# One decoder layer step on one core: the last expert pair written out as up, up, down, down, its weights loaded in that order, and w1 loaded as 32 KB per partition

## The chip, the cores and the metric

The kernel runs on one core of a Trainium2 chip. The metric is the device time of one execution in microseconds; lower is better. A core has five instruction streams: TensorE (PE; its weight loads are listed as PEld), VectorE (DVE), ScalarE (ACT), GpSimd (POOL) and SyncE (SP). In this kernel SP does nothing but wait for semaphores and issue DMAs, and the 16 DMA engines of the core carry them out.

## What is computed

One layer of a hybrid decoder for 320 tokens (256 of a prompt, 64 of samples), D = 1024, all in float32. A token mixer of three gated branches comes first; then a mixture of experts: every token goes to 4 of 32 experts, and every expert is a clamped SwiGLU with its own weights. The part that the change touches, cut from the reference:

```python
def expert_block(args):
    xb, e = args
    h = xb @ w1[e] + b1[e]                       # w1[e]: 1024 x 2048
    g = jnp.minimum(h[:, :D_FF], SWIGLU_LIMIT)
    lin = jnp.clip(h[:, D_FF:], -SWIGLU_LIMIT, SWIGLU_LIMIT)
    act = g * jax.nn.sigmoid(SWIGLU_ALPHA * g) * (lin + 1.0)
    return act @ w2[e] + b2[e]                   # w2[e]: 1024 x 1024
...
y_p = layer_norm(DN_ALPHA * y_p + f_p, ln2_g[l], ln2_b[l])
```

An expert's weights are 8 MB (w1) and 4 MB (w2), 384 MB for all 32; each is read from HBM once.

## The kernel before

The token mixer fills roughly the first quarter of the time. The rest is a loop over 16 pairs of experts (`pair` on PE, ACT and DVE). An expert takes at most 64 tokens in one pass; further passes run only if an expert has more, and in the profiled execution none does.

For expert e (`par` is 0 for the first of a pair and 1 for the second) PE does, in this order:

- up: 8 steps k, each 4 matmuls of 512 columns with one eighth of w1 (L1736). Step k begins, for even k, with a wait for the piece of w1 that holds k and k+1. At k = 4 the bias of the down product is written (L1731). In the first expert of a pair, the results of the pair before are spread back to the tokens by `combine_part`, one part after each of k = 1 to 4 and the fifth after the gather (L1695, L1698).
- gather for the next pair: `gather_rows` (L1371) and, in the second expert, `gather_turn` (L1681), which transposes the gathered rows. The second half of the turn comes after the second expert's down product.
- the activation is computed by DVE and ACT meanwhile; PE transposes it (`act_s`, L1752), in the second expert also the pick matrix (L1759), writes the next up product's bias (L1688), and waits until ACT has copied the turned activation (L804).
- down: 2 halves of 8 matmuls with w2 (L1779). Then ACT and DVE copy the 64 rows out of PSUM into `ypair`.

Weights come in pieces of 2 MB, 16 KB in each of 128 partitions. Six buffers (`big`) and a seventh (`spare`) hold them: four pieces of w1 (buffers 4, 5, 1, 2) and the first half of w2 (buffer 0) for every expert, and for the second half of w2 buffer 3 or `spare` in turn. SP issues in a fixed order, each load behind a wait: `others` loads the four w1 pieces and the first w2 half of an expert, and each waits until PE has freed that same buffer in the expert before (`slot_free` after k = 1, 3, 5 and after the first half of down; `up_done` after k = 7); `last` loads the second w2 half, as soon as the expert two before has finished (`y_done`). So the order on SP's queue is w1 (four pieces), w2 first half, then the second half of the next expert's w2, and so on. All of them run on one queue, in order.

After the last pair PE leaves the loop, loads the number of passes from SBUF into a register (`value_load`, L1798), branches over the code for further passes, waits for `ypair`, and spreads the last pair's results (`LAST_PARTS`); DVE adds them, normalises, and SP writes the result.

Of the kernel before, what the change touches and what calls it, by code (L numbers as in the profile page):

```python
# [109 lines left out]
def build(nc, a, o):  # L110

    ctx = ExitStack()
    with ctx:
# [15 lines left out]
        def small(name, shape, dt=F32):  # L129
# [75 lines left out]
        actT = at("actT", [P, 4, 2, CAP], rJ + 6144)  # L205
        pickT = at("pickT", [P, T], rJ + 8192)
# [54 lines left out]
        npass = small("npass", [1, 1], I32)  # L261
# [5 lines left out]
        spare_full = sem("spare_full")  # L267
        slot_free = sem("slot_free")
# [24 lines left out]
        lg_ready, ge_ready, mask_ready, ebias_ready, npass_ready = (sem(n) for n in (  # L293
            "lg_ready", "ge_ready", "mask_ready", "ebias_ready", "npass_ready"))
# [93 lines left out]
        UP_PARTS = [(GB, 0), (GB, 1), (LB, 0), (LB, 1)]  # L388
# [18 lines left out]
        def _(sp):  # L407
# [4 lines left out]
            for n, key in enumerate(slots):  # L412
# [8 lines left out]
                elif n == HR - 1:  # L421
# [4 lines left out]
                    sp.dma_start(wr[:, :, :].rearrange("p (j k) e -> p j k e", k=2),  # L426
                                 a["w_r"].rearrange("(j p k) e -> p j k e", p=P, k=2)).then_inc(const_in, 16)
# [44 lines left out]
            with sp.Fori(0, PAIRS - 2) as i:  # L472
# [9 lines left out]
            sp.wait_ge(npass_ready, 1)  # L482
            passes = sp.value_load(npass[0:1, 0:1], min_val=1, max_val=PASSES)
            with sp.If(passes > 1):
                with sp.Fori(1, passes) as q:
                    with sp.Fori(1, PAIRS + 1) as i:
                        for par in range(2):
                            others(q, 2 * i - 2 + par, par)
                            last(q, 2 * i - 2 + par, par)
# [15 lines left out]
        def _(pool):  # L505
# [77 lines left out]
            for i, w in enumerate(("ln1_g", "ln1_b")):  # L583
                pool.dma_start(gb1[:, i, :].rearrange("p (j k) -> p j k", k=2),
                               a[w].rearrange("(j p k) -> p j k", p=P, k=2)).then_inc(gb1_in, 16)
# [30 lines left out]
        def _(act):  # L616
# [202 lines left out]
            for i, to in enumerate((g2s, b2ln)):  # L819
                for h in range(2):  # L820
                    r = slice(64 * h, 64 * h + 64)
                    act.copy(to[r, :], ln2[r, i, HALF * h:HALF * h + HALF]).then_inc(norm2_ready, 1)
            pair(0, 0)
            with act.Fori(1, PAIRS) as i:
                pair(0, i)
            act.wait_ge(npass_ready, 1)
            passes = act.value_load(npass[0:1, 0:1], min_val=1, max_val=PASSES)
            with act.If(passes > 1):
                with act.Fori(1, passes) as q:
                    for h in range(2):  # L830
                        rows_gathered(q * (PAIRS + 1), h)
                    for h in range(2):
                        gathered(q * (PAIRS + 1), h)
                    with act.Fori(0, PAIRS) as i:
                        pair(q, i)
# [9 lines left out]
        def _(dve):  # L845
# [397 lines left out]
            def pair(q, i, first=False):  # L1243

                n = q * PAIRS + i
                dve.wait_ge(rows_done, 2 * (q * (PAIRS + 1) + i + 1))
                picks(i + 1)
# [6 lines left out]
                ins.then_inc(pickg_ready, 1)  # L1254
                if first:
# [11 lines left out]
                for par in range(2):  # L1267
                    e = 2 * n + par

                    dve.wait_ge(up_done, e + 1)  # L1270
                    dve.tensor_scalar(gm[:, :], ps[:, GB, :], SW_LIMIT, None, ALU.min).then_inc(gm_ready, 1)  # L1271
                    dve.tensor_scalar(lin[:, :], ps[:, LB, :], -SW_LIMIT, SW_LIMIT, ALU.max, ALU.min)\
                       .then_inc(lin_ready, 1)
                    dve.wait_ge(lin_ready, e + 1)
                    dve.wait_ge(sg_ready, e + 1)
                    dve.scalar_tensor_tensor(out=act_s[:, :], in0=lin[:, :], scalar=1.0, in1=sg[:, :],
                                             op0=ALU.add, op1=ALU.mult).then_inc(act_ready, 1)
# [15 lines left out]
            dve.tensor_scalar(npass[:, :], cmax[:, 1:2], 1.0, None, ALU.add).then_inc(npass_ready, 1)  # L1293
            dve.wait_ge(npass_ready, 1)
# [8 lines left out]
            with dve.Fori(1, PAIRS) as i:  # L1303
                pair(0, i)
            passes = dve.value_load(npass[0:1, 0:1], min_val=1, max_val=PASSES)
            with dve.If(passes > 1):
                with dve.Fori(1, passes) as q:
                    dve.wait_ge(rows_done, q * (2 * PAIRS + 2))
# [3 lines left out]
                    dve.wait_ge(slots_moved, q)  # L1312
# [532 lines left out]
```

## Time and profile before

| | |
|---|---|
| median of 3 runs | 1313.09 us (1312.64 to 1314.96) |
| profiled execution | 1314.51 us, span 1312.7 us |
| PE busy | 1251.3 us, 95% of the span |
| DVE / ACT / POOL busy | 396.7 / 275.6 / 209.4 us |
| DMA | 464.82 MB in 76955 packets, mean 354 GB/s |
| `big` and `spare` loads | 192 of 2048 KB each |

A page gives the busy time of each engine, the span in 40 slices, the DMA queues, and the chain of work that ended last, followed back from the end: each piece either worked or waited for the piece named before it. Matmul records overlap: a fp32 matmul stands as two records of about 590 ns, and the next pair starts 430 ns later, so a busy PE is not a PE at its peak, and step lengths are taken from the chain.

### The profile page before, as it was taken

Reading aid. Unit: us, or ns where it says so; the run is one execution under the profiler, and the core shown is the slowest. Engines: PE = TensorE matmul, PEld = TensorE weight load, DVE = VectorE, ACT = ScalarE, POOL = GpSimd, SP = SyncE. Lnnn points to the kernel's source line nnn. Section 1 sums busy time; section 2 is a strip of 40 time slices with the busy share of each in tenths; the row PEclk is TensorE's granted clock in tenths of the full one; section 3 lists DMA queues with packets and bytes.
Section 4 is the critical chain, followed back from the end, with each engine's and each line's share of the span. In section 5 each row is a group of like instructions: output and inputs, shape, how many; then the busy total and the mean of one; then the engine's idle time right before and its main releaser. Section 6 shows DMA issues by size and latency. Waiting matters only on the chain.

```text
span 1312.7 us, 16064 instructions
## 1 busy us (share of the span) xinstructions
PE 1251.3 (95%) x6478; PEld 652.3 (50%) x6478; DVE 396.7 (30%) x748; ACT 275.6 (21%) x460; POOL 209.4 (16%) x92
## 2 busy tenths in 40 slices
PE   7999999999999999999999999999999999999995
PEld 7989889999943333333333333333333333333332
DVE  3544482465841121202112121212112121211215
ACT  3434442433331011111101011110101011110102
POOL 5655167775400000000000000000000000000000
PEclk9989999999999999999999999999999999999998
DMA  9553675745859999999999999999999999999992
GB/s 323 183 169 124 212 233 175 217 149 192 299 228 429 427 427 429 428 427 430 427 429 430 427 429 429 427 430 429 427 430 428 427 430 427 429 429 427 429 429 92
DMA packets 76955, 464.82 MB, mean 354 GB/s; under 512 B 5137, under 2 KB 43589, under 8 KB 52240
## 3 DMA queue, kind: packets, MB, share of 16 engines
q1 hardware_dynamic: 75328, 459.18, 85.7%
q0 software_dynamic: 1520, 5.12, 1.2%
q8 instruction: 26, 0.43, 0.1%
q14 instruction: 9, 0.07, 0.0%
q10 hardware_dynamic: 72, 0.03, 0.0%
HBM read 461.52 MB, written 2.90 MB: 354 GB/s over the span
## 4 chain that ended last, share of the span: by engine, by line
PE 72%; DMA 22%; DVE 2%; ACT 1%; POOL 1%; issue 1%; SPq 0%; DVEq 0%; ACTq 0%
PE ps L1736 25%; DMA big<-in_w 22%; PE ps L1389 17%; PE ps L1779 11%; PE ps L1695 5%; PE ps L1371 4%; PE ps L1400 2%; PE ps L1681 2%; PE ps L1476 1%; PE ps L1495 1%; PE ps L1752 1%; POOL ring_lo L549 1%; PE ps L1688 1%; PE ps L1759 1%; PE ps L1731 0%
## 5 line engine op out<-in xcount | busy, mean ns | idle before, releaser
L1736 PE MATMUL ps<-big,xg 128*64 128x512 f32 x2048 | 466.7, 597 | 28.5 <-DMA big<-in_w 28.2
L1736 PEld LDWEIGHTS ps<-big,xg 128*64 128x64 f32 x2048 | 138.2, 136 | 322.7 <-issue 252.9
L549 POOL TENSOR_TENSOR ring_lo<-ring,w_hi 128x2048 fp32r<-128x2048 f32 x39 | 185.6, 4765 | 111.6 <-ACT w_hi L628 111.5
L1779 PE MATMUL ps<-big,actT 128*64 128x512 f32 x768 | 171.0, 594 | 2.1
L601 POOL TENSOR_TENSOR yacc<-yacc,ln 128x512 f32<-128x512 f32 x1 | 1.6, 1646 | 948.4 <-ACT yacc L839 948.4
L801 ACT ACTIVATE sg<-gm 128x512 f32<-128x512 f32 x32 | 20.2, 631 | 541.4 <-DVE gm L1271 541.4
L1271 DVE TENSOR_SCALAR gm<-ps 128x512 f32<-128x512 f32 x32 | 22.1, 692 | 317.3 <-PE ps L1736 317.3
L1779 PEld LDWEIGHTS ps<-big,actT 128*64 128x64 f32 x768 | 53.0, 136 | 104.8 <-issue 91.8
L1241 DVE TENSOR_TENSOR yacc<-ps,yacc 128x512 f32<-128x512 f32 x75 | 51.9, 692 | 150.8 <-PE ps L1695 142.4
L1232 DVE COPY ypair<-ps 64x512 f32<-64x512 f32 x32 | 22.2, 694 | 236.0 <-PE ps L1779 236.0
L628 ACT CAST w_hi<-ring 128x2048 fp32r<-128x2048 f32 x39 | 74.0, 1901 | 49.6 <-PE ps L1389 33.4
L1695 PE MATMUL ps<-ypair,pickT 128*128 128x512 f32 x128 | 71.2, 642 | 0.0
L1389 PE MATMUL ps<-xT_hi,w_hi 128*128 128x320 f32 x384 | 65.7, 314 | 2.0 <-DVE w_hi L884 2.0
L1389 PE MATMUL ps<-xT_hi,ring_lo 128*128 128x320 f32 x384 | 64.5, 310 | 1.2 <-POOL ring_lo L549 1.2
L1389 PE MATMUL ps<-xT_lo,w_hi 128*128 128x320 f32 x384 | 65.1, 312 | 0.0
L809 ACT COPY ypair<-ps 64x512 f32<-64x512 f32 x32 | 18.5, 579 | 208.8 <-PE ps L1779 208.8
L1389 PEld LDWEIGHTS ps<-xT_hi,w_hi 128*128 128x128 f32 x384 | 59.1, 191 | 2.3 <-issue 2.1
L1389 PEld LDWEIGHTS ps<-xT_lo,w_hi 128*128 128x128 f32 x384 | 59.3, 191 | 0.0
L1389 PEld LDWEIGHTS ps<-xT_hi,ring_lo 128*128 128x128 f32 x384 | 58.4, 188 | 1.7 <-POOL ring_lo L549 1.7
L1779 PE MATMUL ps<-spare,actT 128*64 128x512 f32 x256 | 57.6, 592 | 0.0
L792 ACT ACTIVATE xg<-ps,gb 128x128 f32<-128x128 f32 x136 | 51.0, 461 | 1.5
L1371 PE MATMUL ps<-x_hi,pick 128*128 128x512 f32 (+1 forms) x102 | 48.0, 471 | 0.0
(297 smaller groups left out, 1121.9 us busy)
## 6 DMA issues: line engine op xcount, KB each, us to landing
big<-in_w SPq DMA_DIRECT2D x176, 2048.0 KB, 23.0
spare<-in_w SPq DMA_DIRECT2D x16, 2048.0 KB, 24.4
ring<-in_w_in SPq DMA_DIRECT2D x24, 1024.0 KB, 5.6
ring<-in_cache_mem_k SPq DMA_DIRECT2D x4, 1024.0 KB, 5.2
ring<-in_cache_mem_v SPq DMA_DIRECT2D x4, 1024.0 KB, 6.7
ring<-in_w_a_out SPq DMA_DIRECT2D x4, 1024.0 KB, 9.8
ring<-in_w_o SPq DMA_DIRECT2D x4, 1024.0 KB, 4.9
ring<-in_w_mk SPq DMA_DIRECT2D x2, 1024.0 KB, 5.5
```

Source lines behind the costliest of these rows:

```text
L549: pool.tensor_tensor(ring_lo[:, SLOTS[key] % HR, :], slot(*key), w_hi[:, SPLITS.index(key) % 2, :].bitcast(F32), ALU.subtract)\
L628: act.copy(w_hi[:, i % 2, :], slot(*key)).then_inc(w_high, 1)
L792: ins = act.activation(xg[:, k, :, :].rearrange("p e c -> p (e c)"), ps[:, XG + h, P * (k % 4):P * (k % 4) + P], ACT.Identity, bias=gb1[:, ...
L1232: dve.tensor_copy(ypair[row:row + CAP, HALF:D], ps[CAP:2 * CAP, YB, :]).then_inc(y_right_out, 1)
L1241: dve.tensor_tensor(total(t), ps[:, O0 + t % 2, :], total(t), ALU.add).then_inc(part_added, 1)
L1371: ins = pe.matmul(out, lhsT, rhs, start=(k == 0), stop=(k == last))
L1389: ins = pe.matmul(out, w[:, k, cols], rhs[x_part][:, k, :], start=(step + k == 0), stop=(step == 2 and k == nk - 1))
L1400: return pe.matmul(out, src[:, k, tokens], w[:, k, :], **flags)
L1681: ins = pe.transpose(ps[:, XG + h, P * k:P * k + P], every_other, ident[:, :])
L1695: return pe.matmul(out, pickT[:, P * tt:P * tt + P], ypair[:, HALF * dh:HALF * dh + HALF], start=True, stop=True)
L1736: ins = pe.matmul(ps[CAP * hh:CAP * hh + CAP, b, :], xg[:, k, par, :], big[:, w1_big, SLOT * kk + 512 * p:SLOT * kk + 512 * p + 512], star ...
L1779: ins = pe.matmul(ps[CAP * dh:CAP * dh + CAP, YB, :], actT[:, kk, j, :], w[:, kk, 512 * dh:512 * dh + 512], start=False, stop=(j == 1 and ...
```

## The change

Two things are changed, and some bookkeeping with them.

1. The w1 rows of an expert are laid out so that a partition holds 4 neighbouring rows instead of 2. From expert 2 on, w1 comes as two loads of 4 MB (`load_wide`), 32 KB in one piece per partition, instead of four of 2 MB. The first goes out when step k = 3 of the expert before is done, the second when its up product is done; PE waits for a whole load, at k = 0 and k = 4. Experts 0 and 1 keep the four pieces. To match, the transposes that make `x1T` and `xg` pick every fourth column instead of every second, and the router weight and the layer-norm columns are loaded in the same order. w2 is loaded as before.
2. The last pair leaves the loop and becomes `final_pair`: up of expert 30, up of expert 31, down of 30, down of 31, with no gather for a next pair. Its up product for 31 goes to the two PSUM banks that the gather would use. Its weights are issued as w1(30), w1(31), w2(30), the second half of w2(31), and last the first half of w2(31), as two loads of 1 MB into the buffer that the first piece of w1(31) frees. Down of 31 takes the second half first. The load of the pass count into a register and the branch over the further passes come before `final_pair` instead of after the last pair, on all engines.

Of the diff, the parts for SP and PE (the last function is PE's; ACT and DVE have a `final_pair` in the same order):

```diff
+        final_actT = at("final_actT", [P, 4, 2, CAP], rD + 3072)
...
+            def w1_half(e, h):
+                return a["w1"][e, HALF * h:HALF * h + HALF, :].rearrange("e (p k) n -> p (e k n)", k=4)
+            def load_wide(e, h):
+                sp.dma_start(big[:, EXPERT_BIGS[2 * h]:EXPERT_BIGS[2 * h] + 2, :].rearrange("p b n -> p (b n)"), w1_half(e, h))\
+                    .then_inc(wide_full[h], 16)
...
-                    src = a["w1"][e, 2 * P * j:2 * P * (j + 1), :].rearrange("e (p k) n -> p (e k n)", k=2)
+                    src = w1_half(e, j // 2)[:, BIG * (j % 2):BIG * (j % 2) + BIG]
...
-            def others(q, e, par):
+            def others(q, e, par, narrow=False):
                 before = q * NE + e - 1
                 for j in range(BIGS - 1):
+                    if j < W1_BIGS and j % 2 == 0 and not narrow:
+                        continue
                     if j == W1_BIGS - 1:
                         sp.wait_ge(up_done, before + 1)
                     else:
                         sp.wait_ge(slot_free, before * FREED + (j if j < W1_BIGS else j - 1) + 1)
-                    load(bass.ds(e, 1), par, j)
+                    if j < W1_BIGS and not narrow:
+                        load_wide(bass.ds(e, 1), j // 2)
+                    else:
+                        load(bass.ds(e, 1), par, j)
...
             others(0, NE - 3, 1)
-            last(0, NE - 2, 0)
-            others(0, NE - 2, 0)
-            others(0, NE - 1, 1)
-            last(0, NE - 1, 1)
...
+            more = sp.value_load(nmore[0:1, 0:1], min_val=0, max_val=PASSES - 1)
...
+            e0 = more * NE + (NE - 2)
+            for par in range(2):
+                sp.wait_ge(slot_free, more * (NE * FREED) + (NE - 3 + par) * FREED + 2)
+                load_wide(slice(NE - 2 + par, NE - 1 + par), 0)
+                sp.wait_ge(up_done, e0 + par)
+                load_wide(slice(NE - 2 + par, NE - 1 + par), 1)
+            for j in range(W1_BIGS, BIGS):
+                load(slice(NE - 2, NE - 1), 0, j)
+            sp.wait_ge(y_done, e0)
+            load(slice(NE - 1, NE), 1, BIGS - 1)
+            sp.wait_ge(slot_free, e0 * FREED + FREED)
+            for h in range(2):
+                src = a["w2"][NE - 1:NE, 0:4 * P, :].rearrange("e (p k) n -> p (e k) n", k=4)[:, 2 * h:2 * h + 2, :]
+                sp.dma_start(big[:, EXPERT_BIGS[0], SLOT * h:SLOT * h + SLOT].rearrange("p (k n) -> p k n", k=2), src)\
+                    .then_inc(final_full[h], 16)
...
+            def final_pair(more):
+                pe.wait_ge(xg_ready, 2 * g + 1)
+                for k in range(KD):
+                    if k == KD // 2:
+                        pe.wait_ge(xg_ready, 2 * g + 2)
+                        down_bias(0)
+                    up_step(e0, 0, k, FINAL_BANKS[0])
+                    if 1 <= k <= 4:
+                        combine_part(before, k - 1)
+                combine_part(before, 4)
+                up_bias(n, 1, FINAL_BANKS[1])
+                for k in range(KD):
+                    up_step(e0 + 1, 1, k, FINAL_BANKS[1])
+                    if k == 2:
+                        act_turn(e0)
+                pick_turn(n)
+                pe.wait_ge(actT_ready, e0 + 1)
+                for j in range(2):
...
+                    if j == 0:
+                        act_turn(e0 + 1)
+                pe.wait_ge(y_left_out, e0 + 1)
+                pe.wait_ge(y_right_out, e0 + 1)
+                down_bias(1)
...
+                for kk in range(4):
+                    down_step(final_actT, spare[:, :], 1, kk, False)
+                for kk in range(4):
+                    if kk % 2 == 0:
+                        pe.wait_ge(final_full[kk // 2], 16)
+                    ins = down_step(final_actT, big[:, EXPERT_BIGS[0], :], 0, kk, kk == 3)
...
-            with pe.Fori(1, PAIRS) as i:
+            with pe.Fori(1, PAIRS - 1) as i:
                 pair(0, i)
...
+            final_pair(more)
```

The instructions stand in this order. First SP's queue from the loads of expert 29 on, before (`big` and `spare` are the weight buffers, the bracket is the semaphore waited for; 128x4096 is a piece of 2 MB):

```order
L441 DMA big<-in_w 128x4096 [waits slot_free] x3
L441 DMA big<-in_w 128x4096 [waits up_done]
L441 DMA big<-in_w 128x4096 [waits slot_free]
L441 DMA big<-in_w 128x4096 [waits y_done]
L441 DMA big<-in_w 128x4096 [waits slot_free] x3
L441 DMA big<-in_w 128x4096 [waits up_done]
L441 DMA big<-in_w 128x4096 [waits slot_free] x4
L441 DMA big<-in_w 128x4096 [waits up_done]
L441 DMA big<-in_w 128x4096 [waits slot_free]
L441 DMA spare<-in_w 128x4096 [waits y_done]
```

and with the change, from the first load of expert 30 on (128x8192 is a load of 4 MB, 128x2048 one of 1 MB; ISA and REGISTER_ALU compute a register):

```order
L440 DMA big<-in_w 128x8192 [waits slot_free]
L518 ISA
L440 DMA big<-in_w 128x8192 [waits up_done]
L516 REGISTER_ALU
L440 DMA big<-in_w 128x8192 [waits slot_free]
L518 REGISTER_ALU
L440 DMA big<-in_w 128x8192 [waits up_done]
L454 DMA big<-in_w 128x4096 x2
L454 DMA spare<-in_w 128x4096 [waits y_done]
L524 ISA
L527 DMA big<-in_w 128x2048 [waits slot_free]
L527 DMA big<-in_w 128x2048
```

The two halves of w2(30), which stood ahead of w1(31), now stand behind it, and no load stands between the second load of w1(30) and the first of w1(31).

PE between the up products of the two experts of the last pair, before (in the loop's body; L1736 is up, L1371 the gather, L1698 the last combine part, L1752 the turn of the activation, L1688 the next bias, L1779 down):

```order
L1371 MATMUL ps<-x_lo,pick 128x512
L1371 MATMUL ps<-x_hi,pick 128x512
L1371 MATMUL ps<-x_lo,pick 128x512
L1709 REGISTER_ALU
L1698 MATMUL ps<-ypair,pickT 64x512 x2
L1752 MATMUL ps<-ident,act_s 128x128 x4
L1688 MATMUL ps<-b1s,sel 64x512 x4
L1779 MATMUL ps<-big,actT 64x512 x8
L1772 ISA
L1779 MATMUL ps<-big,actT 64x512 x8
L1734 REGISTER_ALU
L1736 MATMUL ps<-big,xg 64x512 x16
```

and with the change (L1779 is now up, L1825 the last combine part, L1769 the next bias, L1804 the turn of the activation):

```order
L1779 MATMUL ps<-big,xg 64x512 x12
L1836 REGISTER_ALU
L1825 MATMUL ps<-ypair,pickT 64x512 x2
L1767 ISA
L1769 MATMUL ps<-b1s,sel 64x512 x4
L1777 ISA
L1779 MATMUL ps<-big,xg 64x512 x12
L1801 REGISTER_ALU
L1804 MATMUL ps<-ident,act_s 128x128 x4
L1779 MATMUL ps<-big,xg 64x512 x20
```

The gather and the down product are gone from between the two up products, and the turn of the first activation stands behind step k = 2 of the second up.

PE at its end, before (L1759 turns the pick matrix, L1681 the gathered rows):

```order
L1757 REGISTER_ALU
L1759 MATMUL ps<-ident,pickg 128x128 x2
L1759 MATMUL ps<-ident,pickg 128x64
L1688 MATMUL ps<-b1s,sel 64x512 x4
L1779 MATMUL ps<-big,actT 64x512 x8
L1779 MATMUL ps<-spare,actT 64x512 x8
L1677 REGISTER_ALU
L1681 MATMUL ps<-ident,xrow 128x128 x4
L1795 REGISTER_ALU
L1795 COMPARE_AND_BRANCH
```

and with the change (L1794 is down, L1813 the turn of the pick matrix, L1788 the bias of down):

```order
L1813 MATMUL ps<-ident,pickg 128x128 x2
L1813 MATMUL ps<-ident,pickg 128x64
L1911 REGISTER_ALU
L1794 MATMUL ps<-big,actT 64x512 x8
L1801 REGISTER_ALU
L1804 MATMUL ps<-ident,act_s 128x128 x4
L1911 REGISTER_ALU
L1794 MATMUL ps<-big,actT 64x512 x8
L1788 MATMUL ps<-b2s,sel 64x512 x2
L1794 MATMUL ps<-spare,final_actT 64x512 x8
L1794 MATMUL ps<-big,final_actT 64x512 x8
```

The down product of expert 30 has moved here, and the last matmuls read the buffer that the two loads of 1 MB fill. The register load and the branch (L1795, L1798, L1799 before) have moved ahead of the last pair.

## Rows read from the trace of the kernel before

**Rows 1.** The page, DMA busy share in 40 slices of the span, tenths.

```profile
DMA  9553675745859999999999999999999999999992
```

**Rows 2.** Windows 640 to 1200 us: stretch, busy by engine, PEclk, DMA share, GB/s.

```profile
640.00:1200.00 560.00, 536.75 (x2360) 184.05 (x2358) 111.97 (x236) 75.03 (x158) 0.00 (x0) 1.00 1.01 428
```

**Rows 3.** Waits, 640 to 1200 us: who for whom, us in total, times, longest.

```profile
PEld ps L1736 <- DMA big<-in_w: 51.7, 37, 2.1
```

**Rows 4.** Chain of waits at the end: start us, us, what.

```profile
1197.73 24.57 DMA big<-in_w
...
1222.35 3.65 PE ps L1736 x16
1226.00 1.78 PE ps L1371 x6
1227.79 0.68 PE ps L1681 x4
1228.46 0.54 PE ps L1752 x4
1229.00 0.42 PE ps L1759 x3
1229.42 0.55 PE ps L1688 x4
1229.98 6.87 PE ps L1779 x32
1236.85 0.67 PE ps L1681 x4
1237.52 3.58 PE ps L1736 x16
1241.10 1.06 PE ps L1695 x2
1242.16 1.87 PE ps L1736 x8
...
1248.01 0.34 PE ps L1731 x2
...
1251.12 5.30 PE ps L1736 x24
...
1258.20 1.01 PE ps L1698 x4
...
1267.66 6.87 PE ps L1736 x32
1274.53 0.22 PE ps L1731 x2
...
1292.51 0.70 DVE ypair L1232
1293.22 0.87 issue
```

**Rows 5.** Loads into big issued at 376.5 us, onto an empty queue.

```profile
DMA to landing us min/median/max: 8.0/8.0/8.0
```

**Rows 6.** Loads into big issued from 400 to 420 us.

```profile
DMA to landing us min/median/max: 13.5/15.1/17.7
```

**Rows 7.** Loads into big issued from 640 to 1200 us.

```profile
DMA to landing us min/median/max: 21.5/24.4/25.5
```

**Rows 8.** DMA packets 640 to 1200 us: count, MB, then queue, share of 16 engines.

```profile
DMA packets 16467, 239.92 MB, mean 428 GB/s; under 512 B 1824, under 2 KB 1824, under 8 KB 1824
...
q1 hardware_dynamic: 16467, 239.92, 100.6%
```

**Rows 9.** DMA queue, w_o loads, 281 to 302 us: packets, MB, share.

```profile
q1 hardware_dynamic: 3120, 3.15, 45.9%
```

**Rows 10.** DMA queue, w_in loads, 259.8 to 273.9 us.

```profile
q1 hardware_dynamic: 2080, 2.10, 45.4%
```

**Rows 11.** DMA queue, one memory-key load, 113 to 118 us.

```profile
q1 hardware_dynamic: 528, 1.05, 54.7%
```

More of the change, by code:

```diff
@@ L471, in _ @@
                 load(slice(0, 1), 0, j)
-            with sp.Fori(0, PAIRS - 2) as i:
+            others(0, 1, 1, narrow=True)
+            last(0, 2, 0)
+            others(0, 2, 0)
+            last(0, 3, 1)
+            with sp.Fori(1, PAIRS - 2) as i:
                 for par in (1, 0):
@@ L1254, in pair, with activate, final_pair @@
                 ins.then_inc(pickg_ready, 1)
+            def activate(nth, banks):
+                dve.wait_ge(up_done, nth)
+                dve.tensor_scalar(gm[:, :], ps[:, banks[0], :], SW_LIMIT, None, ALU.min).then_inc(gm_ready, 1)
+                dve.tensor_scalar(lin[:, :], ps[:, banks[1], :], -SW_LIMIT, SW_LIMIT, ALU.max, ALU.min)\
+                   .then_inc(lin_ready, 1)
+                dve.wait_ge(lin_ready, nth)
+                dve.wait_ge(sg_ready, nth)
+                dve.scalar_tensor_tensor(out=act_s[:, :], in0=lin[:, :], scalar=1.0, in1=sg[:, :],
+                                         op0=ALU.add, op1=ALU.mult).then_inc(act_ready, 1)
+            def final_pair(more):
+                n, e0 = more * PAIRS + (PAIRS - 1), more * NE + (NE - 2)
+                gated_picks(PAIRS - 1)
+                for t in range(4):
+                    add_part(more * PAIRS + (PAIRS - 2), t)
+                activate(e0 + 1, FINAL_BANKS[0])
+                add_part(more * PAIRS + (PAIRS - 2), 4)
+                activate(e0 + 2, FINAL_BANKS[1])
+                dve.wait_ge(pickT_turned, n + 1)
+                dve.tensor_copy(pickT[:, :], ps[:, ST, 0:T]).then_inc(pickT_ready, 1)
+                right_output(e0, 0)
+                right_output(e0 + 1, 1)
+            def pair(q, i, first=False):
+                n = q * PAIRS + i
+                dve.wait_ge(rows_done, 2 * (q * (PAIRS + 1) + i + 1))
+                picks(i + 1)
+                gated_picks(i)
                 if first:
@@ L1268, in pair @@
                     e = 2 * n + par
[L1270 to L1277, printed above, removed]
+                    activate(e + 1, UP_BANKS[par])
                     choose(2 * i + par + 2, par)
@@ new lines, in up_step @@
+            def up_step(e, par, k, banks=UP_BANKS[0], first=False):
+                w1_big, kk = EXPERT_BIGS[k // 2], k % 2
+                if first and kk == 0:
+                    pe.wait_ge(big_full[w1_big], 16 * (e + 1))
+                elif not first and k % 4 == 0:
+                    pe.wait_ge(wide_full[k // 4], 16 * (e - 1))
+                for p in range(4):
+                    ins = pe.matmul(up_out(banks, p), xg[:, k, par, :],
+                                    big[:, w1_big, SLOT * kk + 512 * p:SLOT * kk + 512 * p + 512],
+                                    start=False, stop=(k == KD - 1))
+                if kk == 1:
+                    ins.then_inc(slot_free if k < KD - 1 else up_done, 1)
@@ new lines, in down_bias, with down_step @@
+            def down_bias(par):
+                for dh in range(2):
+                    pe.matmul(ps[CAP * dh:CAP * dh + CAP, YB, :], sel[:, par, :],
+                              b2s[:, 512 * dh:512 * dh + 512], start=True, stop=False)
+            def down_step(turned_act, w, j, kk, stop):
+                for dh in range(2):
+                    ins = pe.matmul(ps[CAP * dh:CAP * dh + CAP, YB, :], turned_act[:, kk, j, :],
+                                    w.rearrange("p (k n) -> p k n", k=4)[:, kk, 512 * dh:512 * dh + 512],
+                                    start=False, stop=stop)
+                return ins
@@ new lines, in act_turn, with pick_turn @@
+            def act_turn(e):
+                pe.wait_ge(act_ready, e + 1)
+                for c in range(4):
+                    every_fourth = act_s[:, :].rearrange("s (p k) -> s k p", k=4)[:, c, :]
+                    ins = pe.transpose(ps[:, AT, P * c:P * c + P], every_fourth, ident[:, :])
+                ins.then_inc(act_turned, 1)
+            def pick_turn(n, first=False):
+                pe.wait_ge(pickg_ready, n + 1)
+                if not first:
+                    pe.wait_ge(part_added, 5 * n)
+                for tt in range(3):
+                    ins = pe.transpose(ps[:, ST, P * tt:P * tt + ROWS[tt]],
+                                       pickg[0:ROWS[tt], tt, :, :].rearrange("p e s -> p (e s)"),
+                                       ident[0:ROWS[tt], 0:ROWS[tt]])
+                ins.then_inc(pickT_turned, 1)
```

187 lines of the change are left out of this document (96 added, 91 removed).

## The prediction

> **What bounds the kernel now.** The page's slices come first: from slice 13 to slice 39 the DMA engines are busy nine tenths or more [rows 1]. The window from 640 to 1200 us says the same in one line: DMA share 1.01, 428 GB/s, the TensorE clock granted at 1.00 (its upper level, 2.4 GHz), and PE busy 536.75 of 560 us [rows 2]. So in the expert loop the weight stream is the bound and PE nearly one. What PE waits for there is the next piece of w1, 51.7 us in 37 waits, none above 2.1 us [rows 3]. SP's loads land 21.5 us or more after their issue in this stretch [rows 7], against 8.0 us for a load on an empty queue [rows 5]. A load of 2 MB takes 2.097 MB / 428.4 GB/s = 4.9 us, so three to four stand ahead of each; the 8.0 is 4.9 of transfer and 3.1 of way.
>
> At the end the bound changes. The last DMA on the chain is a load issued at 1197.73 that lands at 1222.30 (the last piece of w1 of expert 29). Behind it the chain has PE without a wait for data until 1292.5, then the copies out of PSUM (0.70 us) and 0.87 us in which PE waits for nothing shown; the spreading of the last pair begins at 1294.09 [rows 4]. That is 71.8 us after the landing. So a change to the last pair counts through PE's work and through whatever makes PE wait; a change to the stream counts only by how much earlier that piece lands.
>
> **Part 1, 32 KB pieces.** What a packet costs apart from its bytes is read by comparing sizes. In the steady stretch 14643 packets of 16 KB (16467 less the 1824 small markers) took 100.6% of 16 engines for 560 us: 9014 us, 615.6 ns each [rows 8]. A memory-key load of 512 packets of 2 KB took 54.7% of 16 x 5 us, 85.5 ns each [rows 11]; 3072 packets of 1 KB of w_o took 45.9% of 16 x 21 us, 50.2 ns each [rows 9]. From 2 to 16 KB the price is (615.6 - 85.5) / 14 = 37.9 ns per KB, which leaves 9.7 ns per packet; from 1 to 16 KB it is 12.5 ns. Two pieces of 16 KB in one save that once. A wide load has 128 such pieces, 8 per engine, so it takes 8 x 9.7 = 0.078 us less than the two loads that it replaces: 9.71 in place of 9.79 us. The trace has no packet above 16 KB, so this is bounded: 0.100 us by the 1 KB row above, nothing if 16 KB already moves at the price of its bytes, and a loss if pieces 32 KB apart in HBM move worse. For that the nearest rows are the 1 KB packets of w_o, 4 KB apart, and of w_in, 24 KB apart: 50.2 and 50.0 ns [rows 9, 10]; a difference of 0.4% is 0.04 us of 9.79. I take 0.078, from the 2 KB row, the nearest in size to 16 KB.
>
> The trace shows no harm from the distance of the rows. The Trainium skill has a rule against it ("DMA: Bandwidth & Descriptors", Latency and other measured facts): tiles of 16 KiB per partition lose rate when the rows lie a large power of two apart, 207 GB/s at 512 KiB where 214 is full. No run here shows such a pitch; by the rule's 3%, an estimate from that page, a wide load would take 0.3 us more and the whole 20 us more instead of a few less.
>
> The saving counts only until the piece that PE last waits for: experts 2 to 29 have 56 wide loads, 56 x 0.078 = **4.4 us**, by which that landing moves from 1222.30 to an earlier time T.
>
> Does the stream stay full? The first half of a w1 is now asked for one step pair later (k = 3, not k = 1). That is 3.4 us, 5.9 with combine parts between [rows 4]; in the steady stretch a load still has at least 21.5 - 5.9 = 15.6 us to land, above the 8.0 of an empty queue [rows 5, 7], and at the start, from expert 2 on, 13.5 - 3.4 = 10.1 [rows 6]. So nothing there. PE waits in two larger lumps instead of four, on data that comes at the same time: nothing in the sum, as the stream is the bound.
>
> **Part 2, the last pair.** From T on, all by [rows 4]. The DMA queue then holds the first half of w2(29), 4.9 us, and both loads of w1(30), 9.7 each: it is empty at T + 24.3. The next load, the first of w1(31), waits until PE has done step k = 3 of up(30). PE needs for that: bias 0.22 and steps 4 to 7 of up(29), 6.87; gather 1.78, its turn 0.68, turn of the activation 0.54, of the pick matrix 0.42, next bias 0.55, down 6.87, second turn 0.67; that is T + 18.6. Then the register load and branch, which I price at the 0.87 us that stand at the end before. Then up(30): 3.58, combine part 1.06, 1.87, 1.06, 1.87. Done at **T + 28.9**. With 3.1 of way and 9.7 of transfer the load lands at T + 41.7 and the second at T + 51.4. So the queue has a hole of 7.7 us that was not there: before, w2(30) stood between.
>
> PE meanwhile: rest of up(30) 1.06 + 0.34 + 1.72 + 1.06 + 5.30, fifth combine part 1.01, bias 0.55: T + 40.0, and it waits 1.7 us for the first load. Four steps and the turn of the activation, 6.87 + 0.54: T + 49.1, and it waits 2.3 us for the second. From T + 51.4: four steps 6.87, pick turn 0.42, down(30) with the second activation's turn 6.87 + 0.54, the copies out of PSUM that the next bias must await (0.70, and 0.2 for the last matmul to come out, an estimate from records of 0.59 us started every 0.43), bias 0.22, down(31) 6.87: T + 74.1. The rest of the stream, three loads of 4.9 and two of 2.4 us behind T + 51.4, lands at T + 66.1 for the half used first and T + 71.0 for the last, and PE wants them at 67.2 and 72.4: no wait. The copies and the start of the spreading add 0.8, without the 0.87: **T + 74.9**, against 71.8 before. What is saved (two gathers 3.56, turns and a bias, the wait for the activation) is more than eaten by the hole.
>
> The other edits: every fourth column instead of every second costs nothing, since the turn of `act_s`, which already reads every fourth, takes 0.54 and that of `xrow` 0.68 [rows 4]. The register loads on SP, ACT and DVE fall where these wait for PE anyway; if SP's were late, by about 1 us, the first load of w1(30) would still find 4.9 us of queue ahead of it.
>
> **Sum.** 74.9 - 71.8 = +3.1; less 4.4: **-1.3 us**. The sum is made against the profiled execution (1314.51 us, of which 1312.7 is the span), which was 1.4 us above the median; I take the difference off the median: 1313.09 - 1.3 = **1311.8 us**, with 1310.6 at 0.100 us per wide load. Less than 0.2%, 2.6 us, can hardly be told from no change here.
>
> **Rivals.**
> (a) The piece size brings nothing: the 16 KB packets already run at the price of their bytes, or the 32 KB pieces are cut in two again, and the change does not do what it says. For it: the 9.7 ns rest on one short load of small packets, and nothing above 16 KB was seen. Against: 1 and 2 KB give a like rest. Then the hole stands alone: wide loads of 9.79 end the path at T + 75.1, +3.3, **1316.4 us**, slower. It decides when a wide load saves less than 0.012 us; at 0.055 the two parts cancel.
> (b) The distance of the rows slows the stream: each 1% is 58 x 0.098 = 5.7 us on top of that, 1% gives **1322.1 us**; 0.4% gives 1318.7. Against: 4 KB and 24 KB cost the same. This is the mechanism of the page named above.
> (c) No hole: the queue still has work when the first load of w1(31) is asked for. Then PE's two waits (1.7 and 2.3) fall away, T + 70.9, -0.9 - 4.4, **1307.8 us**. It would need 7.7 us more in the queue or PE that much earlier; the order of SP's queue speaks against it.
> (d) A packet's own price is larger than both rows say: above 0.104 us per wide load the sum passes -2.6, and at 0.13 it is 3.1 - 7.3, **1308.9 us**.
>
> **Chances.** My forecast, between -2.6 and +2.6, 0.58; (a) 0.20, (b) 0.04, (c) 0.06, (d) 0.12. Faster is (c) and (d), 0.18; slower (a) and (b), 0.24; same 0.58. The range from 1308.6 to 1317.6 takes in the forecast, (a), and most of (d); (c), what of (b) is above 0.3%, and the rest of (d) are left out.
>
> **What would show it.** In the profile after: packets of 32 KB (about 7700 fewer than 76955), and loads of 4 MB landing 9.71 us apart in the steady stretch, not 9.79; no gap in the DMA share until about 1242 us, and then one of 7 to 8 us; two PE waits for `big` there of about 1.7 and 2.3 us; PE through from the second to the end without one, but for about 1 us ahead of the last down; the pass count loaded ahead of the last pair, and no idle 0.87 at the end. Wrong if the gap is missing, if wide loads do not land faster, or if the gap in the queue does not reach PE.

## The result and the profile after

The changed kernel takes **1319.24 us** (median of 5 runs, 1317.79 to 1320.22) where the kernel before takes 1313.06 (1311.09 to 1314.96) on the same chip: ratio 1.0047, 95% interval [1.0036, 1.0058], **6.2 us slower**. The forecast was 1311.8 us and no difference that can be told; 1319.24 lies above the range.

The profiled execution took 1319.45 us, span 1317.7. The page's slices show the DMA engines full up to slice 37, and then the gap in the weight stream that was forecast and that stands nowhere in [rows 1].

```profile
DMA  9553675745769999999999999999999999999693
...
DMA packets 68207, 464.86 MB, mean 353 GB/s; under 512 B 3682, under 2 KB 42390, under 8 KB 51041
```

The steady stretch, in the windows view (columns: stretch, busy by engine, PEclk, DMA share, GB/s) and the waits of the same stretch, of PE's weight loads (PEld) and of its matmuls (who for whom: us in total, times, longest), answers to [rows 2, 3]:

```profile
640.00:1200.00 560.00, 535.30 (x2365) 188.65 (x2365) 113.13 (x238) 75.62 (x158) 0.00 (x0) 1.00 1.00 431
```

```profile
PEld ps L1779 <- DMA big<-in_w: 30.9, 19, 2.3
PE ps L1779 <- DMA big<-in_w: 22.8, 19, 1.6
```

431 GB/s against 428: here the change does what it was meant to do. The weight loads wait 19 times instead of 37; the matmuls wait as long in all as before, 22.8 us, in 19 waits instead of 27 (22.0 us). What the change costs stands in the chain of waits of the last pair (start us, us, what), which answers to [rows 4]:

```profile
1197.20 19.87 DMA big<-in_w
1217.07 0.04 issue
1217.11 7.09 PE ps L1779 x32
...
1235.05 0.69 PE ps L1758 x4
...
1237.28 2.54 issue
1239.82 5.01 PE ps L1779 x16
1244.83 1.06 PE ps L1822 x2
...
1254.84 5.33 PE ps L1779 x24
1260.17 0.02 issue
1260.18 14.32 DMA big<-in_w
1274.50 0.04 issue
1274.55 7.09 PE ps L1779 x32
...
1299.10 1.09 PE ps L1825 x4
```

The landing T is at 1217.07. PE finishes the last turn of pair 14 at 1235.74 and begins the last pair only at 1239.82, with 2.54 us of "issue" on the chain; its first 16 matmul records, which are the steps k = 0 and 1, then take 5.01 us, elsewhere 3.58. PE's timeline has the pause in one row (start us, us, what, count, [idle before it and what ended it]):

```profile
1234.98 0.75 PE L1758 MATMUL ps<-ident,xrow 128*128 128x128 f32 x4
1239.82 5.01 PE L1779 MATMUL ps<-big,xg 128*64 128x512 f32 x16 [4.08 <-issue]
```

In the middle of the pause, 1236 to 1240 us, two packets of the instruction queues stand in the DMA view (queue: packets, MB, share of 16 engines), and the windows view shows the granted clock at its lower level (0.50, 1.2 GHz) for the 3.3 us after it, with the DMA nearly idle from there to 1250:

```profile
q8 instruction: 1, 0.02, 1.6%
q14 instruction: 1, 0.01, 0.9%
```

```profile
1236.00:1239.20 3.20, 0.00 (x0) 0.00 (x0) 1.42 (x6) 1.27 (x4) 0.00 (x0) 1.00 0.66 274
1239.20:1242.50 3.30, 2.69 (x8) 0.86 (x10) 0.00 (x0) 0.00 (x0) 0.00 (x0) 0.50 0.04 15
1242.60:1250.00 7.40, 7.40 (x30) 2.05 (x28) 1.38 (x2) 0.00 (x0) 0.00 (x0) 1.00 0.01 2
```

**Where the 5.0 us between the two profiles are.** The time up to the issue of the first load of w1(1) differs from profile to profile whatever the kernel (372.4 to 376.9 us in all of them); it was 1.81 us shorter in this one. From there to T it is 842.42 us, before 845.84: -3.42. From T to the first spreading matmul it is 82.03 us, before 71.8: +10.2. The tail behind that is the same 18.6. So -1.8 - 3.4 + 10.2 = +5.0, the difference of the spans; without the first term, which is not the kernel's, +6.8.

### The profile page after: what moved, and what is told of

Read it like the earlier page. It is cut to its first block, busy times and chain, and to the rows that moved or that the text cites. A ratio compares the mean times of both kernels' runs of the same rounds, so it can differ in the third digit from the quotient of the medians.

```text
span 1317.7 us, 15740 instructions
## 1 busy us (share of the span) xinstructions
PE 1243.4 (94%) x6454; PEld 654.5 (50%) x6454; DVE 395.6 (30%) x744; ACT 271.2 (21%) x450; POOL 209.2 (16%) x92
## 4 chain that ended last, share of the span: by engine, by line
PE 72%; DMA 22%; ACT 2%; DVE 2%; issue 1%; POOL 1%; SPq 0%; ACTq 0%; DVEq 0%
PE ps L1779 27%; DMA big<-in_w 22%; PE ps L1468 17%; PE ps L1794 10%; PE ps L1822 5%; PE ps L1450 3%; PE ps L1479 2%; PE ps L1825 1%; PE ps L1555 1%; PE ps L1804 1%; PE ps L1574 1%; POOL ring_lo L588 1%; ACT actT L843 1%; PE ps L1788 0%; ACT w_hi L667 0%
## 5 line engine op out<-in xcount | busy, mean ns | idle before, releaser
L1779 PE MATMUL ps<-big,xg 128*64 128x512 f32 x2048 | 463.5, 597 | 40.2 <-DMA big<-in_w 35.8
L1779 PEld LDWEIGHTS ps<-big,xg 128*64 128x64 f32 x2048 | 141.5, 137 | 328.5 <-issue 277.4
L1794 PE MATMUL ps<-big,actT 128*64 128x512 f32 x752 | 167.8, 594 | 3.1 <-ACT actT L843 3.0
L1794 PEld LDWEIGHTS ps<-big,actT 128*64 128x64 f32 x752 | 52.7, 136 | 102.2 <-issue 101.2
L1794 PE MATMUL ps<-spare,actT 128*64 128x512 f32 x240 | 54.1, 592 | 0.0
L831 ACT ACTIVATE xg<-ps,gb 128x128 f32<-128x128 f32 x128 | 47.9, 460 | 1.6
L1822 PEld LDWEIGHTS ps<-ypair,pickT 128*128 128x128 f32 x128 | 19.3, 188 | 50.9 <-issue 50.9
```

Source lines behind the costliest of these rows:

```text
L831: ins = act.activation(xg[:, k, :, :].rearrange("p e c -> p (e c)"), ps[:, XG + h, P * (k % 4):P * (k % 4) + P], ACT.Identity, bias=gb1[:, ...
L1779: ins = pe.matmul(up_out(banks, p), xg[:, k, par, :], big[:, w1_big, SLOT * kk + 512 * p:SLOT * kk + 512 * p + 512], start=False, stop=(k ...
L1794: ins = pe.matmul(ps[CAP * dh:CAP * dh + CAP, YB, :], turned_act[:, kk, j, :], w.rearrange("p (k n) -> p k n", k=4)[:, kk, 512 * dh:512 * ...
L1822: return pe.matmul(out, pickT[:, P * tt:P * tt + P], ypair[:, HALF * dh:HALF * dh + HALF], start=True, stop=True)
```

## The experiments

The theory after this reading: the loss comes from PE's pause at the register load and branch, and from the 4 MB loads of w1(31), which make PE wait for what the pause delayed. Rivals: the 32 KB pieces harm the stream; the order up, up, down, down costs this by itself. Below, T is the landing of the last piece of w1(29), "start to T" counts from the issue of the first load of w1(1), and ratios are to the kernel before on the same chip (its medians 1310.8 to 1312.2 us).

**One part alone.** `pieces_only` takes the kernel before and gives it the wide loads; `pair_only` takes the kernel after and loads all of w1 as pieces of 2 MB:

```diff
-            def others(q, e, par, narrow=False):
+            def others(q, e, par, narrow=True):
...
-                load_wide(slice(NE - 2 + par, NE - 1 + par), 0)
...
+                for j in range(W1_BIGS):
...
+                    load(slice(NE - 2 + par, NE - 1 + par), par, j)
```

> The first part of the change alone: w1 of experts 2 to 31 in loads of 4 MB, the last pair in the loop as before. Theory (the pieces land in 9.71 us as forecast, and PE, which takes up at k = 4 and not at k = 6 behind the last one, gives most of it back): T comes 3.4 to 4.4 us earlier, 3.4 us of steps more behind it: -1 to 0 against the kernel before, 1311.3 to 1312.3 us. For expert 31 the loads of the last pair wait for later steps than before, with a full queue: nothing. Rival (the pieces of 32 KB cost the stream at some place that the steady stretch doesn't show, and the slower time is theirs): 1316 to 1319.

> The second part alone: the last pair as up, up, down, down, all w1 in pieces of 2 MB (16 KB per partition, taken from rows that lie 32 KB apart). Theory (no waits on pieces of 4 MB, but the pause at the branch and its half clock stay): loads of 2 MB land 4.89 us apart as before, so the distance of the rows costs nothing; T at 1222 as before; the hole in the queue stays, PE's two waits for 4 MB are gone; the spreading begins 76.5 - 3.4 = 73.1 us behind T, 71.8 before: +1.3 us, 1313.5 us, between 1312.5 and 1315. Rival (the order up, up, down, down itself costs the 6 us, whatever the size of the pieces): 1318 to 1319.

`pieces_only`: 1312.77 us (1310.06 to 1315.05), ratio 1.0009 [0.9999, 1.0019]. Start to T is 842.75 us, 3.1 less than before, and as expected PE then has four steps to do where it had two. It also waits 0.86 us for the first load of w1(30), where no wait was expected; the time is 0.5 us above the expected range and far below the rival's. `pair_only`: 1313.37 us (1311.12 to 1315.28), 1.0016 [1.0007, 1.0025]; start to T 845.82 us as before, T to the spreading 72.6 us (expected 73.1). Its stream in the steady stretch is that of [rows 8], with rows in HBM 32 KB apart instead of 16:

```profile
DMA packets 16468, 239.89 MB, mean 428 GB/s; under 512 B 1827, under 2 KB 1827, under 8 KB 1827
```

So the distance of the rows costs nothing, and rival (b) falls. The pause stands in `pair_only` too, 3.39 us. The two parts alone give ratios 0.0009 and 0.0016 above 1, both together 0.0047: by the ratios about half of the loss needs both. By the profiles, from the first load of w1(1) to the spreading, it is more: +1.0 and +0.8 us alone, +6.8 together.

**w1(31) in small pieces.** `w1_31_narrow` is the changed kernel with the last expert's w1 as four loads of 2 MB, each behind the step that frees its buffer:

```diff
+            for j in range(W1_BIGS):
+                if j < W1_BIGS - 1:
+                    sp.wait_ge(slot_free, e0 * FREED + (j + 1))
+                else:
+                    sp.wait_ge(up_done, e0 + 1)
+                load(slice(NE - 1, NE), 1, j)
```

> The changed kernel with w1 of expert 31 alone in four pieces of 2 MB, each asked for when the buffer is free (after k = 1, 3, 5, 7 of expert 30); the pause ahead of the last pair stays. Theory C (what makes PE wait in up(31) is that a load of 4 MB cannot be asked for before k = 3 and is used only when it has landed whole): the first piece goes out some 5 us earlier, PE's waits for big in up(31) fall from 3.6 and about 4 us to under 1 us in all, and the whole is about 5.5 us shorter than the changed kernel, 1313 to 1315. Rival (the hole in the queue counts, because the DMA stream is the bound there): PE's end moves by no more than 2 us, 1317 to 1319.

1312.58 us (1310.93 to 1316.11), ratio 1.0003 [0.999, 1.0015]: 0.4 us below the expected range, with 5.5 us less behind T: 76.5 us to the spreading instead of 82.0. From 1240 to 1300 us PE no longer waits for a load; the pause stays:

```profile
PE ps L1784 <- issue: 3.8, 1, 3.8
PE ps L1793 <- DVE ypair L1292: 0.9, 1, 0.9
PE ps L1830 <- DVE ypair L1292: 0.9, 1, 0.9
```

A piece of 2 MB on the empty queue lands 7.3 us after its issue here, the load of 4 MB in the kernel after 13.05, and with four pieces the first goes out already after k = 1.

**What the pause is.** `load_early` moves PE's register load behind pair 0 and leaves the branch. `no_branch` leaves out PE's code for further passes, and with it the branch. `branch_short` keeps the register load and the branch, and leaves out the pairs and the gather's turn under it:

```diff
             with pe.If(more > 0):
                 with pe.Fori(0, more) as q:
-                    pair(q, PAIRS - 1)
                     pe.wait_ge(xg_ready, (q + 1) * (2 * PAIRS + 2))
                     for h in range(2):
                         gather_rows((q + 1) * (PAIRS + 1), h)
-                    for h in range(2):
-                        gather_turn((q + 1) * (PAIRS + 1), h)
-                    with pe.Fori(0, PAIRS - 1) as i:
-                        pair(q + 1, i)
```

> The changed kernel with PE's register load alone moved ahead of the loop; the branch over the further passes stays in front of the last pair. If the pause is the branch to code that is not there (theory A), about 3 us of the 4.1 us stay, the clock still falls, and the whole is within 1.5 us of the changed kernel, 1317.5 to 1319.5. If it is the register load, the pause is gone and the whole is at 1312 to 1314.

> The changed kernel with PE's code for further passes left out (it does nothing for these inputs), so that there is no branch on PE; the register load stays where it is. Theory (the pause is the jump over code to a place whose instructions have not been brought in): 3.2 of the 4.08 us ahead of the last pair vanish, 0.9 stay, the clock is not lowered, the first 16 records of up(30) take 3.6 and not 5.0 us, and the spreading begins 77.0 to 77.4 us behind the landing (82.0 before): 1314.1 to 1314.6 us. Rival (leaving the loop costs the pause, whatever stands behind it, since no code behind the loop is there): 4.1 us stay, 1319.

> The changed kernel with PE's branch where it is, but with little code under it: PE's pairs of the further passes are left out (they do nothing for these inputs), a wait and the gather's matmuls stay. Theory (what pauses PE is that the place it jumps to lies beyond the code that has been brought in; with a short jump it is there already): the pause ahead of the last pair falls from 4.1 to about 0.9 us or less, the clock is not lowered, the spreading begins 75.6 to 76 us behind the landing of the last piece of w1(29), as without any branch: 6 us below the changed kernel, ratio to the kernel before 1.0005. Rival (a branch taken on a value that has just been computed costs this, however short it is): a pause of 3 to 4 us, half clock behind it, 82 us, ratio 1.0047.

`load_early`: 1318.06 us (1316.38 to 1320.46), 1.0043 [1.0027, 1.006]; the pause is 3.21 us instead of 4.08, and the granted clock still falls:

```profile
1239.20 5.35 PE L1779 MATMUL ps<-big,xg 128*64 128x512 f32 x16 [3.21 <-issue]
```

With load and branch together it is 3.28 to 4.47 us in the other kernels, so the load's own share can't be told from these. `no_branch`: 1311.56 us (1309.84 to 1315.74), 1.0005 [0.9993, 1.0018]; T to the spreading 75.6 us. The whole pause is gone, where 0.9 us of it had been expected to stay for the register load. `branch_short`: 1313.42 us (1310.33 to 1315.51), 1.0011 [1.0002, 1.0021]; 76.4 us. PE's timeline of the last two, at the place of the pause, `branch_short` first:

```profile
1232.78 0.75 PE L1758 MATMUL ps<-ident,xrow 128*128 128x128 f32 x4
1233.46 3.65 PE L1779 MATMUL ps<-big,xg 128*64 128x512 f32 x16
```

```profile
1232.86 0.75 PE L1758 MATMUL ps<-ident,xrow 128*128 128x128 f32 x4
1233.53 3.65 PE L1779 MATMUL ps<-big,xg 128*64 128x512 f32 x16
```

A branch taken on the same register value costs nothing when it jumps over a wait and a gather, and 3.2 us and the clock behind it when it jumps over two written-out pairs. (Of the 0.8 us between 75.6 and 76.4, 0.7 are the second load, 10.88 against 10.20 us behind the first.) So what costs is the code that is jumped over, not the register load, nor its value, nor the leaving of the loop.

Between and beyond these two lengths the runs have two more. The branch of the kernel before and of `pieces_only` jumps over one written-out pair, and 0.87 and 0.47 us of "issue" stand behind the last copies there, against 0.14 in the kernel after, which has no branch at that place. The branch of `mid_29_31_narrow`, the last run below, jumps over four, and its pause is 3.71 us: no longer than with two.

That PE waits in the pause for its code is what the packets of the instruction queues suggest. In each of the eight kernels with the pause a 16 KB packet on queue 8 begins 0.3 to 1.6 us after PE has stopped, also where the branch stands in mid-loop: `branch_mid_narrow`, shown below, has no such packet from 470 to 820 us, and one in its pause (824.4 to 828.3 us):

```profile
q8 instruction: 1, 0.02, 1.7%
```

But such a packet also stands at 1237.1 us in `branch_short`, where PE works on. So the runs show the length of the pause and a packet in it; that PE waits for that packet they don't show.

**Putting the branch elsewhere.** `branch_early` moves the load and the branch to just behind pair 0, `early_and_narrow` does so and has w1(31) in small pieces:

```diff
             pair(0, 0, first=True)
-            with pe.Fori(1, PAIRS - 1) as i:
-                pair(0, i)
             pe.wait_ge(nmore_ready, 1)
             more = pe.value_load(nmore[0:1, 0:1], min_val=0, max_val=PASSES - 1)
             with pe.If(more > 0):
...
+            with pe.Fori(1, PAIRS - 1) as i:
+                pair(more, i)
             final_pair(more)
```

> The changed kernel with PE's register load and branch moved ahead: they follow the first pair, the code for further passes stands there, and the last pair follows the loop directly. Theory A (the 4.1 us in which PE stands ahead of the last pair are the way to code that has to be brought in behind the branch, and the lower clock after it is a result of that pause): PE goes on with up(30) within 0.3 us, its first 16 matmuls take 3.6 us and not 5.0, the first load of w1(31) goes out 29 us or less after the last piece of w1(29) has landed (33.7 with the change), the second has no gap before it, and the whole is about 6 us shorter than the changed kernel, that is 1312 to 1314, no difference from before. Theory B (PE waits for ACT's copy of the gathered rows, as the chain has it): PE starts no earlier, 1318 to 1320.

> Both edits: PE's branch ahead, and w1 of expert 31 in four pieces. If the two causes are apart and both are what theories A and C say, PE runs from the last piece of w1(29) to the end without a wait for data, the spreading of the last pair begins about 71 us after that landing (82 with the change, 71.8 before), and the 4.4 us of the wide loads are left over: about 1308, 5 us faster than before. If the gains overlap, 1312 or more.

`branch_early`: 1319.32 us (1315.03 to 1321.62), 1.0048 [1.0033, 1.0064], a miss. `early_and_narrow`: 1311.16 us (1309.18 to 1314.74), 0.9998 [0.9985, 1.0011], 3 us above what was expected. The first is the time that theory B gave, but not by its mechanism: PE begins up(30) right behind the turn, 18.7 us behind T, and waits for no copy of ACT. Behind T both did what was expected, 76.9 and 70.9 us. But the pause had only moved to 424.75 us (timeline, then windows with the granted clock at 0.50), where the queue is still short [rows 6], and there it made a hole of its own in the DMA:

```profile
424.75 6.45 PE L1779 MATMUL ps<-big,xg 128*64 128x512 f32 x16 [3.28 <-issue]
```

```profile
424.80:428.00 3.20, 3.20 (x8) 0.97 (x10) 0.00 (x0) 0.00 (x0) 0.00 (x0) 0.50 0.89 374
...
431.50:440.00 8.50, 8.50 (x32) 2.15 (x30) 2.08 (x3) 0.00 (x0) 0.00 (x0) 1.00 0.67 247
```

Start to T grew to 847.3 us, 4.9 more than in the changed kernel. Hence the next place: between pairs 7 and 8, where a load has 20 us on the queue, again with w1(31) in small pieces.

```diff
-            with pe.Fori(1, PAIRS - 1) as i:
+            with pe.Fori(1, 8) as i:
                 pair(0, i)
...
+            with pe.Fori(8, PAIRS - 1) as i:
+                pair(more, i)
             final_pair(more)
```

> PE's register load and its branch over the further passes stand behind pair 7, in the stretch where loads land 20 us and more after their issue, and w1 of expert 31 comes as four pieces of 2 MB. Theory (the branch costs PE a pause of about 3.2 us and some 3 us of half clock wherever it stands, and this reaches the end only where the weight queue is too short to cover it): a pause of 3 to 4 us between pairs 7 and 8, no hole in the DMA there, the last piece of w1(29) lands as in the changed kernel (842.4 us after the start), and the spreading begins 70.9 us behind it: 1319.2 - 11.1 = 1308.1 us, between 1306.8 and 1309.5. Rival (PE has no slack in the loop either, so that the pause costs the stream what it cost at pair 1): the landing comes 4.9 us later, 1313, or as with both edits made early, 1311.2.

`branch_mid_narrow`: **1306.42 us** (1306.19 to 1306.69) where the kernel before takes 1310.83, ratio **0.9961 [0.9948, 0.9974]**: faster than both kernels. The pause stands at 828.24 us, with the DMA share at 0.98 around it and no later landing (start to T 842.0 us), and the last pair runs through to the spreading 70.9 us behind T:

```profile
828.24 5.35 PE L1784 MATMUL ps<-big,xg 128*64 128x512 f32 x16 [3.82 <-issue]
```

```profile
822.00:836.00 14.00, 10.18 (x40) 3.14 (x35) 3.35 (x10) 2.08 (x5) 0.00 (x0) 0.88 0.98 418
836.00:850.00 14.00, 14.00 (x57) 4.29 (x53) 3.12 (x5) 0.32 (x1) 0.00 (x0) 1.00 1.02 435
```

```profile
1195.07 19.90 DMA big<-in_w
...
1285.84 1.09 PE ps L1830 x4
```

Two more were run beside it: without any branch on PE, and with w1(29) in small pieces too (PE's wait for that expert is then for each piece, and its pair is written out behind the loop).

> PE's further passes left out (they do nothing for these inputs), so no branch on PE, and w1 of expert 31 in four pieces of 2 MB. Theory (a branch between pairs 7 and 8 costs nothing at the end): the same as with the branch there, 842.0 us from the first load of w1(1) to the landing of the last piece of w1(29), 70.9 us from there to the spreading, ratio to the kernel before 0.9961, 1306.4 us where that is 1310.8. Rival (the pause in the middle still costs part of its 3.8 us): 1 to 4 us below that, ratio 0.993 to 0.995, by an earlier landing.

> The branch between pairs 7 and 8, w1 of experts 29 and 31 in four pieces of 2 MB, the other wide loads kept. Theory (behind the landing that ends the full stream PE has four steps of up(29) to do where the last piece is 4 MB, and two where it is 2 MB): the landing stays at 842.0 us after the first load of w1(1), give or take 0.1, the spreading begins 70.9 - 3.4 = 67.5 us behind it, 3.4 us below the same kernel with w1(29) in two loads: 1303.0 us where the kernel before takes 1310.8, ratio 0.9935. Rival (PE is then the first to wait elsewhere: the second half of w1(30) lands 24.3 us behind T and is wanted 24.6 behind it, and the pieces of w1(31) come later than PE): 1304 to 1306.5, with a wait at k = 4 of up(30) or in up(31).

`no_branch_narrow`: 1306.76 us (1304.97 to 1310.73), 0.9958 [0.9945, 0.9971]; start to T 842.7 us, then 70.9. So no cost of the branch in the middle can be told. `mid_29_31_narrow`: 1306.0 us (1304.7 to 1308.63), 0.9961 [0.9949, 0.9974], a miss: no gain. The 3.4 us that were expected were not there to be had. With w1(29) in two loads PE had waited only 1.57 us for T; with small pieces it does not wait there at all, and its own work fills the time up to T:

```profile
1199.78 7.09 PE ps L1803 x32
1206.86 6.87 PE ps L1788 x32
1213.95 6.87 PE ps L1788 x32
1220.82 1.79 PE ps L1459 x6
...
1252.19 20.44 DMA big<-in_w
1272.67 3.68 PE ps L1803 x16
```

Up(29) ends 1.4 us earlier, counted from the start; then T itself came 0.9 us later (842.9), and PE waited for w2(30) at 1272.67 (0.56 us), so that 0.35 us were left at the spreading.

## Why the prediction was wrong

**The step that failed: "the register load and branch, which I price at the 0.87 us that stand at the end before".** It measured 4.08 us, and the lower clock behind it added 1.4 to the first two steps. The row it was taken from was no fair neighbour: in the kernel before the branch jumps over one written-out pair and not two, and all the time in which PE stands idle around it is 0.95 us:

```profile
1294.09 1.08 PE L1698 MATMUL ps<-ypair,pickT 128*64 128x512 f32 x4 [0.95 <-DVE ypair L1232]
```

The prediction listed this operation as read from a row and gave it no bounds, and none of the rivals was a dearer branch. Laid beside the forecast's own walk (times behind T, us), the kernel after and the one without the branch show how much hung on it:

| | forecast | after | `no_branch` |
|---|---|---|---|
| last turn of pair 14 done | 18.6 | 18.7 | 18.7 |
| up(30) begins | 19.5 | 22.8 | 18.7 |
| first load of w1(31) issued | 28.9 | 33.7 | 28.1 |
| it lands | 41.7 | 46.7 | 40.8 |
| the second lands | 51.4 | 57.4 | 51.0 |
| spreading begins | 74.9 | 82.0 | 75.6 |

Of the 7.1 us between forecast and measurement 4.8 are the pause and its clock (33.65 against 28.9). The rest: the two loads landed 10.73 us apart, not 9.71 (1.0 us), the first took 13.05 us and not 12.8, and the way from there to the spreading was 24.6 us, not 23.5. The pause reached the end whole because the hole in the queue was rightly foreseen: the load of w1(31) hangs on PE's step k = 3, and nothing else is queued. Without the branch the same walk ends 0.7 us off, and that is in part luck: `no_branch` is 0.8 us ahead of the forecast where the load goes out, because its register load costs nothing, and loses 0.5 on the second load and 1.1 behind it, where the four steps, the turn of the pick matrix, down(30) with the turn in it and the bias each take 0.1 to 0.5 us more than their rows.

**Part 1 held, with one term missed.** Wide loads land 9.71 to 9.72 us apart in the steady stretch, as forecast from packets of 2 and 16 KB, where two loads of 2 MB took 9.79: 0.076 us saved by each, forecast 0.078. So rivals (a) and (d) fall too. But T came 3.4 us earlier and not 4.4: "So nothing there", said of the start, was wrong by 1.0 us. The second half of w2(3) lands 5.89 us behind the load ahead of it, before 4.89, in the stretch where the queue is still short. It is late by 0.9 to 1.1 us in `pieces_only`, `load_early` and `mid_29_31_narrow` too; in `w1_31_narrow`, `no_branch` and `no_branch_narrow` a load some 25 us later is late by 0.9 to 1.2 us instead. Each of these late landings, and the one in this stretch of the kernel before, overlaps a 16 KB packet of 1.0 to 1.1 us on instruction queue 8. That is a coincidence in time; the cause was not tried. Of the 8748 packets fewer, 7680 are the wide loads' (60 of 128); the forecast had 7700.

**The other steps.** The hole in the queue is there, 12.4 us by the prediction's reckoning (from T + 24.3 to the issue at T + 33.65 and 3.1 of way), forecast 7.7; so are the two PE waits (2.38 and 2.81 us, forecast 1.7 and 2.3) and the wait ahead of the last down (0.89). The register loads and branches of SP, ACT and DVE cost nothing that reaches PE. Every fourth column instead of every second costs nothing: the turn takes 0.68 us as before. Rival (c), no hole, is what small pieces for w1(31) come near to; its price, T + 70.9, is what was measured once the branch was out of the way, but to the tenth only by luck: up(30) then begins 0.8 us earlier than in the forecast, and the way from there to the spreading is 0.8 us longer. Two readings of the prediction are off, neither of them in the sum. The 51.7 us of [rows 3] are waits of PE's weight loads, which overlap its matmuls; the matmuls waited 22.0 us. And the range of 1317.6 us takes in rival (b) up to 0.2%, not 0.3%.

## What to carry to other kernels

A branch that jumps over long code is a work item of its own: read its pause where it stands, do not take it from another branch, and put it where the bound resource has a long queue, not behind the last step that a load waits for and not at the start of a stream. Large transfers pay where the queue is full; where a load starts on an empty queue behind a compute step, smaller ones start sooner and land sooner, so let the size change where the queue runs dry. Before pricing a cut at a landing, look how long the engine really waits there: no more than that can be won.

## What the runs showed of the hardware

PE's jump over the code of two pairs cost 3.2 to 4.5 us wherever it stood (3.21 alone; 3.28, 3.39, 3.82, 3.83, 4.08 and 4.47 with the register load), over four pairs 3.71, a short jump nothing that can be read. The Trainium skill states the mechanism ("Runtime: NRT & Kernel Launch", Instruction fetch mechanics): a taken branch whose target is not among the code already brought in waits until that code has been fetched by DMA. The runs agree with it: no pause at the short jump; at the long one a pause, with a 16 KB packet on instruction queue 8 in it in all eight kernels. That the packet ends the pause no run shows.

With the pause the granted clock fell to 0.50 for 3.41 us (at the pauses of `branch_early` and `early_and_narrow`, at 424 us, for 6.83 us), although in the kernel after PE had worked without a gap from T to the pause; the first two steps then took 5.0 to 5.4 us (6.45 and 5.87 at 424 us) instead of 3.6. After PE's waits of 2.38 and 2.81 us in the kernel after it did not fall, but in `load_early` and `branch_early` it fell for 3.41 us behind waits of 1.98 and 2.16.

A load of 4 MB that was issued while another of 4 MB was still the only one under way landed 10.2 to 11.4 us behind it (10.73 in the kernel after), 9.71 in the full stream.
